# A hybrid decoder layer on 8 cores: the attention's two inversions as exp of a log on ScalarE

**Trace summary.** One profiled execution on the slowest core, in us unless ns is written; L12 is line 12 of the kernel. 1 busy time (PEld: TensorE's weight loads), 2 busy tenths in 40 slices (PEclk: granted clock), 3 DMA queues, 4 the chain that ended last, 5 costly groups with the idle time before them and its releaser, 6 DMA issues.

```text
span 3319.5 us, 46791 instructions; the slowest of 8 cores (3261.5 to 3319.5 us)
## 1 busy us (share of the span) xinstructions
PE 2646.4 (80%) x14992; PEld 1293.2 (39%) x14992; DVE 2013.6 (61%) x4894; ACT 1205.6 (36%) x1671; POOL 339.9 (10%) x460
## 2 busy tenths in 40 slices
PE   1534787555234998889899999999999998999995
PEld 1211333222122443444445444545444443444442
DVE  2453565435999676777367789746799732333333
ACT  3552555331134222333222244422144423555454
POOL 1000000001000211000111111111111110111110
PEclk9867887797655999989999999999999998999997
DMA  9941655449712999999997576687567687656642
GB/s 166 109 52 44 132 120 111 124 135 139 92 77 102 212 210 230 246 234 231 241 250 168 188 239 205 234 219 191 168 213 220 218 217 234 203 184 209 190 158 84
DMA packets 350703, 580.80 MB, mean 175 GB/s; under 512 B 94464, under 2 KB 231296, under 8 KB 341120
## 3 DMA queue, kind: packets, MB, share of 16 engines
q0 software_dynamic: 169568, 330.07, 44.2%
q1 hardware_dynamic: 180896, 247.74, 24.6%
HBM read 544.99 MB, written 161.48 MB: 213 GB/s over the span
## 4 chain that ended last, share of the span: by engine, by line
PE 60%; DVE 15%; DMA 15%; issue 6%; ACT 4%; DVEq 1%; ACTq 0%; SPq 0%; POOL 0%; POOLq 0%
PE psall L822 22%; PE psall L835 21%; DMA ut<-u_bf 6%; DMA gates<-gstage 3%; PE psall L767 3%; DMA wq<-peer_wq 2%; PE psall L797 2%; PE psall L872 2%; PE psall L749 2%; DMA xin<-x 2%; DVE ohB L1398 2%; PE psall L777 1%; DVE att_den L1231 1%; DVE ohB L1401 1%; DVE tk_eq L1373 1%
## 5 line engine op out<-in xcount | busy, mean ns | idle before, releaser
L822 PE MATMUL psall<-uT,ut 128*128 128x512 bf16 x4096 | 969.1, 385 | 54.3 <-DMA ut<-u_bf 53.4
L835 PE MATMUL psall<-vt,act 128*128 128x512 bf16 x4096 | 950.8, 380 | 0.0
L822 PEld LDWEIGHTS psall<-uT,ut 128*128 128x128 bf16 x4096 | 395.9, 99 | 497.6 <-issue 82.3
L835 PEld LDWEIGHTS psall<-vt,act 128*128 128x128 bf16 x4096 | 392.5, 98 | 437.9 <-issue 4.1
L1425 DVE TENSOR_TENSOR yacc<-yacc,psall 128x1024 f32<-128x1024 f32 x256 | 312.1, 1219 | 299.4 <-PE psall L835 299.4
L1069 ACT CAST gstage<-psall 128x512 bf16<-128x512 f32 x512 | 292.1, 586 | 508.7 <-PE psall L797 448.9
L1092 ACT ACTIVATE hg<-psall 128x1024 bf16<-128x1024 f32 x256 | 262.2, 1024 | 500.4 <-PE psall L822 499.7
L1411 DVE TENSOR_TENSOR act<-hg,gld 128x1024 bf16<-128x1024 bf16 x256 | 176.0, 687 | 347.5 <-ACT hg L1092 343.6
L537 POOL DMA_DIRECT2D ut<-u_bf x256 | 181.8, 711 | 1732.5 <-PE psall L822 1712.0
L797 PE MATMUL psall<-ohA,ohB 128*128 128x128 bf16 x2048 | 217.4, 239 | 157.9 <-DVE ohB L1401 128.6
L797 PEld LDWEIGHTS psall<-ohA,ohB 128*128 128x128 bf16 x2048 | 164.6, 106 | 273.5 <-issue 188.7
(11 more groups left out here) (172 smaller groups left out, 2678.7 us busy)
## 6 DMA issues: line engine op xcount, KB each, us to landing
ut<-u_bf POOLq DMA_DIRECT2D x256, 512.0 KB, 6.0
vt<-v_bf POOLq DMA_DIRECT2D x48, 2048.0 KB, 11.9
gates<-gstage SPq DMA_DIRECT2D x64, 1024.0 KB, 5.3
gld<-gates SPq DMA_DIRECT2D x64, 1024.0 KB, 10.2
u_bf<-peer_ut POOLq DMA_DIRECT2D x32, 1024.0 KB, 13.2
vt<-peer_v POOLq DMA_DIRECT2D x16, 2048.0 KB, 27.7
v_bf<-vt SPq DMA_DIRECT2D x16, 2048.0 KB, 18.5
wq<-peer_wq POOLq DMA_DIRECT2D x64, 256.0 KB, 9.4
```

The lines of the kernel that those rows point to most:

```text
L822: ins = e.matmul(bank(i2), lhsT=ut[z % NUT][:, i2, k, :], rhs=uT[:, k, b * 512:(b + 1) * 512], start=(k == 0), stop=(k == 7))
L835: ins = e.matmul(bank(2 + 4 * (tt % 2) + hf), lhsT=act[u % 2][:, i, tt * 128:(tt + 1) * 128], rhs=vt[u % 2][:, i, hf * 512:(hf + 1) * 512] ...
```

**Starting point.**

| what | value |
|---|---|
| time, median of 3 runs | 3291.66 us (3282.47 to 3298.6) |
| the profiled execution | 3321.04 us, its slowest core's span 3319.5 us |
| spans of the 8 cores | 3261.5 to 3319.5 us |
| granted TensorE clock, mean of each core | 0.902 to 0.910 |
| busy, of the span: TensorE, VectorE, ScalarE | 80%, 61%, 36% |
| attention, 313.3 to 629.7 us: TensorE, VectorE, ScalarE busy | 237.0, 177.3, 154.9 of 316.4 us |
| attention: granted clock, GB/s | 0.82, 117 |

**Task.**

```python
u = rmsnorm(h) ; z = u @ w_in                 # branches: RG-LRU x, gate, q, k, v
y_lru = rg_lru(conv(x_lru)) * gelu(gate)
for window, dilation in ((128,1), (512,4), (2048,16)):
    s = q.k + bias, masked ; m = max(s) ; e = exp(s - m)
    den = sum(e) ; o = (e @ v) / den ; lse = m + log(den)
y_att = sum over the three of softmax(lse) * o
y = concat(rmsnorm(y_lru), rmsnorm(y_att)) ; h = h + y @ w_out
h = h + peer_ffn(rmsnorm(h))                  # 128*128 experts, top 16 of 8 heads
h = h + sigmoid(rmsnorm(h) @ w_gate) * (p @ w_proj)
out = rmsnorm(h)
```

**Change tried.** Both inversions of attention leave VectorE. For the softmax sums, `sums_copy` takes Ln of bank 5 on its way to dsb, and then Exp of -1 times it in place; 1/den is exp(-ln den). The signal s_yd stands at the Ln. ScalarE waits for its own Ln before the Exp, and the Exp gives a new signal, s_rden, for which `normalised` waits; its reciprocal is gone. For the group's root, ScalarE takes Ln of the mean square plus epsilon in place of Sqrt, and then Exp of -0.5 times it; a new signal, s_rstd3, lets `group_normed` begin, whose reciprocal is gone too. `group_normed` also waits for the y3 of its block by s_y3. The other reciprocals of the kernel stay.

```diff
--- before.py
+++ after.py
@@ -288,6 +288,7 @@
     s_bias = [sem(f"bias_landed{j}") for j in range(2)]
     s_pps, s_pev = sem("qkv_psum_full"), sem("qkv_psum_read")
     s_S, s_tS, s_pT, s_PV = sem("scores_full"), sem("scores_biased"), sem("scores_exp"), sem("values_summed")
+    s_rden, s_rstd3 = sem("attention_sums_inverted"), sem("attention_rstd_done")
     s_yd, s_y3, s_gn = sem("attention_sums_read"), sem("attention_out"), sem("attention_normed")
     s_vst, s_v4, s_v16 = sem("v_rows_stored"), sem("v_by_4_landed"), sem("v_by_16_landed")
     s_wo, s_wops, s_woe = sem("w_out_landed"), sem("out_proj_full"), sem("out_proj_added")
@@ -967,7 +968,10 @@
             if kind == "norm":
                 e.wait_ge(s_gss, 4 + 4 * x + 4)
                 e.wait_ge(s_gn, x)
-                e.activation(out=rstd3[:], in_=ps, func=AF.Sqrt, scale=1.0 / 512, bias=EPS).then_inc(s_pev, 1)
+
+                e.activation(out=rstd3[:], in_=ps, func=AF.Ln, scale=1.0 / 512, bias=EPS).then_inc(s_pev, 1)
+                e.wait_ge(s_pev, job_no[job] + 1)
+                e.activation(out=rstd3[:], in_=rstd3[:], func=AF.Exp, scale=-0.5).then_inc(s_rstd3, 1)
                 return
             e.wait_ge(s_pps, proj_no[job] + 1)
             b, c = x // 4, x % 4
@@ -1002,7 +1006,9 @@
             if bc >= 1:
                 e.wait_ge(s_y3, bc)
             e.copy(out=ysb[:], in_=bank(4))
-            e.copy(out=dsb[:], in_=bank(5)).then_inc(s_yd, 1)
+            e.activation(out=dsb[:], in_=bank(5), func=AF.Ln).then_inc(s_yd, 1)
+            e.wait_ge(s_yd, bc + 1)
+            e.activation(out=dsb[:], in_=dsb[:], func=AF.Exp, scale=-1.0).then_inc(s_rden, 1)
 
         def square_out(b, c):
             i = 4 * b + c
@@ -1227,17 +1233,14 @@
                             op=ALU.add).then_inc(s_tS, 1)
 
         def normalised(bc):
-            e.wait_ge(s_yd, bc + 1)
-            dv.step(e.reciprocal(out=dsb[:], in_=dsb[:]))
+            e.wait_ge(s_rden, bc + 1)
             if bc >= 4:
                 e.wait_ge(s_gsq, 4 + bc // 4 * 4)
-            dv.settle(e)
             e.tensor_tensor(out=y3[:, bc % 4, :], in0=ysb[:], in1=dsb[:], op=ALU.mult).then_inc(s_y3, 1)
 
         def group_normed(b):
-            e.wait_ge(s_pev, job_no[("norm", b)] + 1)
-            dv.step(e.reciprocal(out=rstd3[:], in_=rstd3[:]))
-            dv.settle(e)
+            e.wait_ge(s_rstd3, b + 1)
+            e.wait_ge(s_y3, 4 * b + 4)
             for c in range(4):
                 ins = e.scalar_tensor_tensor(out=yT[:, 4 + c, b * 512:(b + 1) * 512], in0=y3[:, c, :],
                                              scalar=cv[:, 36 + c:37 + c], in1=rstd3[:], op0=ALU.mult, op1=ALU.mult)
```

**Outcome.** The kernel now needs 1.2% less time.

The changed kernel takes 3252.11 us in the median of its runs, the kernel before 3290.39 us in the runs beside it. The ratio is 0.9876, with a 95% interval from 0.984 to 0.9913: about 41 us, where 50 were forecast; the time lies inside the range of 3224 to 3266. Some executions of either kernel run in a slower state, with a lower granted clock on part of the cores (3510.88 us in one of the changed kernel's four), and the ratios here leave these out. Measured again (e9), the ratio was 0.9866 (0.9833 to 0.9899), about 44 us.

What follows compares the result with a forecast made beforehand. TensorE looked like the bound, held back by waits on VectorE's reciprocals and its half clock. Savings of 21.4 + 28.5 + 3.7 + 3.1 - 1.3 = 55.4 us, less 5, gave 50: 3291.66 to 3242 us, range 3224 to 3266.

Steps and rivals of the forecast that it cites:

- The path and the price of the reciprocals: Attention: VectorE's reciprocals take 3.35 us each, about 40 us of sums and 13 us of root on the path.
- the 1.3 of the next one: Stage after attention: it pays one table load for its Sqrt, 1.3 us lost.
- The pairs with the root: First two chunks of blocks 1 to 3: 9.5 us saved a pair, 28.5 for three.
- Ln and Exp: ScalarE in attention: 0.60 us assumed for each, one table holding both, new Exps mostly hidden by ScalarE's idle time.
- The plain periods: Four column-chunk periods of attention without the root: 3.6 us saved each, a new wait of about 1.3 us remaining.
- the growth of the bias waits: Rival, transfers take half: long bias landings surface in the shorter periods, gain about 30 us, 3262; chance 0.17.
- The gain is the same on each: All cores: they differ, but each gains the same, so 50 us is subtracted from the median.
- The 5 us taken off for the clock: Attention: remaining waits of 1.3 us sometimes pull TensorE's clock down, 3 us each time; 5 us deducted.
- The last block: Two attention periods without projections of keys and values: some 11.5 us each, 3.5 us saved each.
- All behind it as long as before: Stages after attention: a sign of being right was that their length stays as before.
- Slower than before: Rival: ScalarE becomes the last, TensorE waiting for near1's exp behind the new Exp; 3317 us, chance 0.04.
- Tables alternating: Rival: weights' exps keep a table without Ln, two loads per inversion; 3290 us, no change, chance 0.05.

Runs made afterwards that it cites:

- e9: The changed kernel measured once more, unaltered; ratio to the kernel before 0.9866 (0.9833 to 0.9899), attention stage 272.2 us.
- e4: The changed kernel with the 15 casts of the expert table moved behind the attention stage; stage 242.7 us in the mean of the cores.
- e5: The kernel before with the 15 casts of the expert table moved behind the attention stage; stage 303.2 us in the mean of the cores.
- e10: The changed kernel with three smaller bias buffers, loaded a period earlier and ahead of v's stores and loads; ratio to the kernel before 0.9792, stage 248.3 us.
- e11: The kernel before with three smaller bias buffers and the squares' tiles moved, queue order as it was; ratio to the kernel before 0.9956, stage 302.5 us.
- e6: e4 with each of the 16 new Exps of the sums done twice; stage 245.0 us against e4's 242.7.
- e8: e4 without the inversion of the softmax sums, which are copied and multiplied in as they are; stage 239.4 us against e4's 242.7.
- e7: e4 with a one-column Sqrt ahead of each Ln of the sums, forcing two table loads per chunk; stage 305.7 us against e4's 242.7.

**Why the prediction came out as it did.**

- **The path and the price of the reciprocals: right.** The hand reckoning gave 56.7 us for the stage, before the 1.3 of the next one. Two measurements without late transfers lie on either side of it: 60.5 us (e4, e5) and 54.2 with the biases ahead (e10, e11). Core 1, the one that the forecast was read from, gained 57.8 us even in the changed kernel as it stands (316.4 to 258.6). The loop of scores, bias, exp and values did take the reciprocal's place as the latest, with a wait of 1.27 us for 1.3. The pairs with the root gained 28.0 us for 28.5, the end 3.7 for 3.1.
- **Ln and Exp: right.** 0.60 and 0.63 us, one table for all, about 3 us on the path for the 16 Exps of the sums.
- **The plain periods: wrong, and this is the step that failed.** The sum had 4 x 3.6 = 14.4 us for them and the runs gave 2.2. It was not the loop: without the casts the same four gained 12.8. The periods after were reckoned at 13.6 us and are 13.4 where no bias is late. What the sum had put at nothing is the growth of the bias waits, priced only as a rival, with a gain of about 30 and a chance of 0.17. It happened in part: 18.0 us became 31.1 in the mean of the cores. On seven of them the waits grew, by 5 us on core 1 and by 31 on core 7 (14.3 to 45.5); on core 6 they shrank by 3. The trace of before had the sizes: a period of 13.6 us against landings of 10.4 in the middle and 15.6 at most, and a store of v, ahead of the bias in its queue, of 11.05 us, now 12.83. The sum counted that store in the first block alone.
- **"The gain is the same on each" core: wrong.** The stage shortened by 57.8 us on core 1 and by 23.1 on core 7 (313.0 to 289.9). The kernel's time is that of its slowest core, and that was core 7.
- **The 5 us taken off for the clock: of the right kind.** In blocks 1 and 2 of core 1 the clock stayed at 1.00, but in the last block it fell to half behind waits of 1.59 us and less, without the casts as well. There the last block gained 5.8 us for 7.0, and all the parts behind the first block came out 3.0 us below their forecast (50.0 for 53.0). How much of this is the clock no run separates.
- **The last block: a period sized too short.** "Some 11.5" us were forecast; it takes 12.6 in the changed kernel and 12.3 without the casts. The reckoning had no wait of near0's values for the Ln there.
- **The stage "50 to 55 us shorter": wrong**, it was 43. The time itself came within 10 us of the forecast in part by luck. The parts of the stage came out 13.7 us below the sum, 12.2 of them in the plain periods; 5 had been taken off for another reason; 50 - 13.7 + 5 = 41.3, against the 41 measured.
- **"All behind it as long as before": not settled.** In the profiled executions what lies behind the stage took 2647.4 us in the mean, against 2664.1, but that execution of before was 29 us above the median of its kernel.
- **Slower than before: out** by e6 and e8. **Tables alternating: did not happen**, and would have meant no change (e7).

**What to carry to other kernels.**

Before a long instruction is taken off the path, ask what has been landing in its shadow: compare the new period with the longest landings of the trace, not with the middle one, look at what stands ahead of a load in its queue, and do it for more than one core. A table of two functions is worth checking by one row in which both follow a single load, since two loads per chunk would have taken this whole gain. Where a short wait on another engine's work is followed by the half clock, the wait costs more than its length. And a gain in one stage is compared with the whole kernel like with like, mean with mean and slowest core with slowest core, before it is said that nothing is lost behind.

**What the runs showed of the hardware.**

- TensorE's granted clock did not follow the length of one wait. Waits of 1.27 us in every period left it at 1.00 over 68 us on core 1, and the same wait was followed by 0.51 on core 7; a wait of 1.59 us and one of 0.93 behind it were followed by 0.50 over 6.6 us, waits of 2.13 and 2.66 us by work at half clock. A projection of eight matmuls took 1.90 us at the full level and 3.53 to 3.60 at the half.
- A table load takes 1.28 us and is followed at once by the next instruction, also when two stand 0.2 us apart; 32 of them, with 16 Sqrts of one column, lengthened the stage by 63 us, 2.0 us for each load, through what waited for them.
- A bias of 768 KB landed in 4.3 to 5.1 us, by the middle landing of each core, with no cast beside it, and in 9.1 to 14.8 with the casts of the expert table on another queue.
- Two cores that run the same program side by side took 258.6 and 289.9 us for the same stage; their bias waits were 22.0 and 45.5 us.
